# A decoder layer on eight cores: the first pass's conv, gates, turns and exponentials in another order

### What is the reference?

```python
def layer(x, lru_buf, h0, pool_buf, ffn_buf, start, ...weights...):
    h = rmsnorm(x, norm1_g)
    z = jnp.einsum('bsd,de->bse', h, w_in)          # (1024 -> 512 zx, 512 zg, 512 zp)
    zx, zg, zp = z[..., :D_LRU], z[..., D_LRU:2 * D_LRU], z[..., 2 * D_LRU:]
    xc, new_lru_buf = causal_dwconv(zx, lru_buf, lru_conv_w, lru_conv_b)   # 4 taps
    hl, h_last = rg_lru(xc, h0, lru_wa, lru_ba, lru_wx, lru_bx, lru_lambda)
    lru_out = hl * jax.nn.gelu(zg)
    pool_out, new_pool_buf = pool_mixer(zp, pool_buf, pool_w, pool_scale, start)
    x = x + jnp.einsum('bse,ed->bsd', jnp.concatenate([lru_out, pool_out], -1), w_out)
    u = jnp.einsum('bsd,df->bsf', rmsnorm(x, norm2_g), ffn_up)
    uc, new_ffn_buf = causal_dwconv(u, ffn_buf, ffn_conv_w, ffn_conv_b)    # 3 taps
    x = x + jnp.einsum('bsf,fd->bsd', jax.nn.gelu(uc[..., :D_FF]) * uc[..., D_FF:], ffn_down)
    return x, ...

def rg_lru(x, h0, wa, ba, wx, bx, lam):
    r = sigmoid(x @ wa + ba)                         # per head of 64
    i = sigmoid(x @ wx + bx)
    log_a = -8 * r * softplus(-lam)
    a = exp(log_a)
    # h[t] = a[t] * h[t-1] + sqrt(1 - a[t]^2) * i[t] * x[t], as a scan
```

### What does the change do?

In the first pass only (and at the start of the second):

- VectorE does the sample's copy, three prompt taps, three sample taps and the cast of one chunk before it goes to the next; before, each step ran over all four chunks. The gates' elementwise products (f1) of chunks 0 and 1 come ahead of the first normed tile, those of 2 and 3 behind it.
- TensorE's gate products stand among the pool's block; the turns of the next four tiles and the bands stand among the gate's block and behind it.
- ScalarE's order follows: tanh among the pool's outputs, squares, turned tiles' copies, gelu and pool outputs mixed. The four exponentials (decay) of the first pass move into the second, one ahead of each conv copy.
- GpSimd issues w_out's load ahead of the fourth tile's norm statistics, no longer behind it.
- The order of PSUM banks follows. In the start-up, the second of two copies moves behind one square.

```diff
@@ def number_zx(k):
-                use_bank(("win", k, c), "v_tap", 8 + c + 1)
+                use_bank(("win", k, c), "v_tap", 3 * c + 3)
@@ GpSimd
-                        for j in n1:
+                        for j in n1[:3]:
                             rstd1(j)
                         e.dma_start(out=w_out_bf, in_=w_out_v[:, :, :]).then_inc(s["in_wout"], 16)
+                        rstd1(n1[3])
@@ TensorE (the order of banks changes in the same way)
-                        for j in N1_OF[0]:
-                            zp_mm(j)
-                        for i in range(4, 8):
-                            w_in_mm(k, i)
+                        zp_mm(0)
+                        zp_mm(1)
+                        gates_mm(k, (0,))
+                        zp_mm(2)
+                        gates_mm(k, (1,))
+                        zp_mm(3)
+                        gates_mm(k, (2, 3))
+                        w_in_mm(k, 4)
+                        w_in_mm(k, 5)
                         n1_turn(n1[0])
-                        gates_mm(k)
+                        w_in_mm(k, 6)
                         n1_turn(n1[1])
+                        w_in_mm(k, 7)
+                        band_mm(0)
                         n1_turn(n1[2])
+                        band_mm(1)
                         n1_turn(n1[3])
-                        for j in N1_OF[0]:
-                            band_mm(j)
+                        band_mm(2)
+                        band_mm(3)
@@ ScalarE
                 n1_sq(1)
+                n1_sq(2)
                 n1_out(0)
-                n1_sq(2)
+                n1_sq(3)
                 n1_out(1)
-                n1_sq(3)
...
                     for c in range(4):
+                        if k == 1:
+                            decay(0, (c,))
                         conv_id(k, c)
                     if k == 0:
-                        for j in N1_OF[0]:
-                            zp_out(j)
+                        zp_out(0)
+                        zp_out(1)
+                        gates(k, (0,))
+                        zp_out(2)
+                        gates(k, (1,))
+                        zp_out(3)
+                        gates(k, (2,))
                         n1_sq(n1[0])
+                        gates(k, (3,))
                         n1_sq(n1[1])
+                        gz_out(k, 0)
                         n1_sq(n1[2])
-                        gz_out(k, 0)
-                        n1_sq(n1[3])
                         gz_out(k, 1)
                         n1_out(n1[0])
+                        n1_sq(n1[3])
                         gz_out(k, 2)
+                        n1_out(n1[1])
                         gz_out(k, 3)
-                        gates(k, (0, 1))
-                        n1_out(n1[1])
-                        gates(k, (2, 3))
+                        pool_out(0)
                         n1_out(n1[2])
+                        pool_out(1)
                         n1_out(n1[3])
-                        decay(k)
-                        for j in N1_OF[0]:
-                            pool_out(j)
+                        pool_out(2)
+                        pool_out(3)
@@ VectorE (sample_taps and cast's part for k == 0 go)
+                def first_conv(c):
+                    bk = bank_of(("win", 0, c))
+                    q.wait_ge(s["a_cid"], c + 1)
+                    e.tensor_copy(out=zxs[:, c, :, 3:3 + LS], in_=as3(bk[:, P0:P0 + NSAMP])).then_inc(s["v_zxs"], 1)
+                    q.wait_ge(s["p_set"], 1)
+                    for j in (2, 1, 0):
+                        sh = 3 - j
+                        if j < 2:
+                            q.wait_ge(s["v_tap"], 3 * c + 2 - j)
+                        o_ = acc[c][:, sh:P0]
+                        e.scalar_tensor_tensor(out=o_, in0=bk[:, 0:P0 - sh], scalar=vcol(V_CW, j * 4 + c), in1=o_, op0=ALU.mult,
+                                               op1=ALU.add).then_inc(s["v_tap"], 1)
+                        q.wait_ge(s["v_zxs"], c + 1)
+                        if j < 2:
+                            q.wait_ge(s["v_stap"], 3 * c + 2 - j)
+                        o_ = as3(acc[c][:, P0:P0 + NSAMP])
+                        e.scalar_tensor_tensor(out=o_, in0=zxs[:, c, :, j:j + LS], scalar=vcol(V_CW, j * 4 + c), in1=o_, op0=ALU.mult,
+                                               op1=ALU.add).then_inc(s["v_stap"], 1)
+                    q.wait_ge(s["v_tap"], 3 * c + 3)
+                    q.wait_ge(s["v_stap"], 3 * c + 3)
+                    e.tensor_copy(out=xcb[c], in_=acc[c]).then_inc(s["v_xcb"], 1)
...
                     if k == 0:
                         for c in range(4):
-                            q.wait_ge(s["a_cid"], c + 1)
-                            e.tensor_copy(out=zxs[:, c, :, 3:3 + LS], in_=as3(bank_of(("win", 0, c))[:, P0:P0 + NSAMP])).then_inc(s["v_zxs"], 1)
-                    taps(k)
-                    if k == 0:
-                        sample_taps()
-                    cast(k)
+                            first_conv(c)
+                    else:
+                        taps(k)
+                        cast(k)
...
                     if k == 0:
-                        for j in n1:
-                            n1_xn(j)
-                        f1(k)
+                        f1(k, (0, 1))
+                        n1_xn(n1[0])
+                        f1(k, (2, 3))
+                        n1_xn(n1[1])
+                        n1_xn(n1[2])
+                        n1_xn(n1[3])
```

More of the change, by code:

```diff
@@ L271, in build_program @@
         if k == 0:
-            for j in N1_OF[0]:
-                number_zp(j)
-            number_zg(k, range(4))
+            number_zp(0)
+            number_zp(1)
+            number_gates(k, (0,))
+            number_zp(2)
+            number_gates(k, (1,))
+            number_zp(3)
+            number_gates(k, (2, 3))
+            number_zg(k, (0, 1))
             number_n1(n1[0])
-            number_gates(k)
+            number_zg(k, (2,))
             number_n1(n1[1])
+            number_zg(k, (3,))
+            number_band(0)
             number_n1(n1[2])
+            number_band(1)
             number_n1(n1[3])
-            for j in N1_OF[0]:
-                number_band(j)
+            number_band(2)
+            number_band(3)
             continue
@@ L1025, in gates, with decay @@
                         act(tr[c][:, 0:L], bank_of(("gate", k, c, "a"))[:, 0:L], AF.Tanh, scale=0.5, bias=dcol(D_HBA, c)).then_inc(s["a_tanh"], 1)
-                def decay(k):
+                def decay(k, cs=(0, 1, 2, 3)):
                     L = seg_len(k)
-                    for c in range(4):
+                    for c in cs:
                         q.wait_ge(s["a_tanh"], 8 * k + 2 * c + 2)
@@ L1225, in taps @@
                             e.scalar_tensor_tensor(out=o_, in0=i_, scalar=vcol(V_CW, j * 4 + c), in1=o_, op0=ALU.mult, op1=ALU.add).then_inc(s["v_tap"], 1)
-                def sample_taps():
-                    for j in (2, 1, 0):
[L1229 to L1236, removed]
+                def first_conv(c):
[3 more added lines that the diff above has]
+                    q.wait_ge(s["p_set"], 1)
+                    for j in (2, 1, 0):
+                        sh = 3 - j
[13 more added lines that the diff above has]
+                    e.tensor_copy(out=xcb[c], in_=acc[c]).then_inc(s["v_xcb"], 1)
                 def cast(k):
@@ L1240, in cast, with f1 @@
                         q.wait_ge(s["v_tap"], 12 * k + 8 + c + 1)
-                        if k == 0:
-                            q.wait_ge(s["v_stap"], 8 + c + 1)
-                        else:
-                            q.wait_ge(s["pe_gate"], 8 * (k - 1) + 2 * c + 2)
+                        q.wait_ge(s["pe_gate"], 8 * (k - 1) + 2 * c + 2)
                         e.tensor_copy(out=xcb[c][:, 0:seg_len(k)], in_=acc[c][:, 0:seg_len(k)]).then_inc(s["v_xcb"], 1)
-                def f1(k):
+                def f1(k, cs=(0, 1, 2, 3)):
                     L = seg_len(k)
-                    for c in range(4):
+                    for c in cs:
                         q.wait_ge(s["a_tanh"], 8 * k + 2 * c + 1)
```

### What did one profiled run look like?

How to read it: one execution, slowest core, us unless ns; L and a number is a source line. 1 busy time by engine, 2 the same in 40 slices (tenths; PEclk the granted TensorE clock), 3 DMA queues, 4 the chain that set the end, 5 groups by cost and what they waited for, 6 DMA issues and landing times.

```text
span 780.2 us, 11376 instructions; the slowest of 8 cores (766.1 to 780.2 us)
## 1 busy us (share of the span) xinstructions
PE 732.7 (94%) x3720; PEld 361.6 (46%) x3720; DVE 497.0 (64%) x733; ACT 372.4 (48%) x605; POOL 248.2 (32%) x263
## 2 busy tenths in 40 slices
PE   1878799999899899999999999999999999999995
PEld 0334344444444455555555555555555444444442
DVE  2365859795868988788888888788785042222222
ACT  4379857765655455555555555565553021110111
POOL 5062041503125454354354344244245010000000
PEclk9998888888889999999999999999999999999998
DMA  9987476645995456264264153153136853333321
GB/s 198 179 251 142 89 188 183 166 92 135 167 245 142 130 51 77 37 82 43 40 82 36 19 55 36 21 55 33 23 54 133 153 157 113 108 109 109 108 81 54
DMA packets 77161, 81.41 MB, mean 104 GB/s; under 512 B 31247, under 2 KB 61583, under 8 KB 77086
## 3 DMA queue, kind: packets, MB, share of 16 engines
q1 hardware_dynamic: 41630, 56.13, 26.8%
q0 software_dynamic: 35472, 24.55, 26.3%
HBM read 79.30 MB, written 19.32 MB: 126 GB/s over the span
## 4 chain that ended last, share of the span: by engine, by line
PE 82%; DVE 5%; DMA 5%; issue 4%; ACT 3%; DVEq 0%; POOL 0%; ACTq 0%; SPq 0%; POOLq 0%
PE ps L887 34%; PE ps L941 23%; PE ps L881 9%; PE ps L865 9%; PE ps L781 5%; DMA sb_arena<-w_in 4%; ACT sb_arena L962 3%; DVE sb_arena L1277 2%; PE ps L804 1%; DMA sb_xa<-xp 1%; DVE sb_arena L1341 1%; PE ps L792 0%; DVE sb_arena L1259 0%; DVE sb_arena L1225 0%; DVE sb_arena L1193 0%
## 5 line engine op out<-in xcount | busy, mean ns | idle before, releaser
L1341 DVE SCALAR_TENSOR_TENSOR sb_arena<-ps,sb_vecs,sb_arena 128x832 f32<-128x832 f32 (+4 forms) x384 | 284.8, 774 | 63.5 <-ACT sb_arena L962 53.3
L887 PE MATMUL ps<-sb_H,sb_xa 128*128 128x418 bf16 (+1 forms) x1536 | 274.6, 339 | 2.1 <-DVE sb_arena L1361 2.1
L962 ACT ACTIVATE sb_arena<-ps,sb_vecs 128x512 f32<-128x512 f32 (+3 forms) x164 | 151.7, 929 | 163.7 <-PE ps L887 134.6
L887 PEld LDWEIGHTS ps<-sb_H,sb_xa 128*128 128x128 bf16 x1536 | 150.2, 98 | 124.6 <-issue 2.5
L962 ACT ACTIVATE sb_arena<-sb_arena 128x832 f32<-128x832 f32 (+5 forms) x126 | 103.1, 833 | 191.0 <-DVE sb_arena L1397 157.2
L633 POOL TENSOR_TENSOR sb_arena<-sb_arena 128x832 bf16<-128x832 f32 (+1 forms) x72 | 125.2, 1739 | 191.7 <-ACT sb_arena L962 152.2
L588 POOL TENSOR_SCALAR sb_stats<-sb_stats 128x1 f32<-128x1 f32 x51 | 17.6, 345 | 257.4 <-ACT sb_arena L962 256.8
L881 PE MATMUL ps<-sb_H,sb_xa 128*128 128x512 bf16 x384 | 86.6, 379 | 0.0
L781 PE MATMUL ps<-sb_H,sb_arena 128*128 128x451 bf16 (+4 forms) x320 | 73.9, 395 | 7.5 <-ACT sb_H L962 3.1
L1397 DVE TENSOR_TENSOR sb_arena<-ps,sb_arena 128x1024 f32<-128x1024 f32 x17 | 20.8, 1224 | 92.5 <-PE ps L941 92.5
L941 PE MATMUL ps<-sb_arena 128*128 128x512 bf16 x340 | 78.9, 379 | 0.0
(11 more groups left out here) (77 smaller groups left out, 516.6 us busy)
## 6 DMA issues: line engine op xcount, KB each, us to landing
sb_xa<-ffn_up POOLq DMA_DIRECT2D x24, 512.0 KB, 10.9
x1s<-sb_arena SPq DMA_DIRECT2D x17, 512.0 KB, 5.5
sb_arena<-x1s SPq DMA_DIRECT2D x17, 512.0 KB, 5.4
y<-sb_arena SPq DMA_DIRECT2D x17, 512.0 KB, 3.8
sb_xa<-xp SPq DMA_DIRECT2D x16, 512.0 KB, 8.2
sb_arena<-xp SPq DMA_DIRECT2D x16, 512.0 KB, 5.1
sb_arena<-ffn_down POOLq DMA_DIRECT2D x5, 512.0 KB, 15.1
sb_arena<-w_in POOLq DMA_DIRECT2D x2, 1024.0 KB, 26.9
```

The lines of the kernel that those rows point to most:

```text
L887: ins = e.matmul(bk[:, SLOT_AT + n0 * i:SLOT_AT + n0 * i + UP_N[i]], lhsT=wt[:, kc, :], rhs=H[:, kc, c0 + n0 * i:c0 + n0 * i + UP_N[i]], s ...
L962: return e.activation(out=out, in_=in_, func=func, **kw)
L1341: e.scalar_tensor_tensor(out=o_, in0=i_, scalar=vcol(V_FCW, a * 48 + ch), in1=o_, op0=ALU.mult, op1=ALU.add).then_inc(s["v_ut"], 1)
```

### What were the times without the change?

| | |
|---|---|
| time, median of 3 runs | 776.12 us (774.42 to 782.3) |
| the profiled execution's own time | 781.78 us |
| its span, slowest core (core 5) | 780.2 us |
| spans of the eight cores | 766.1 to 780.2 us |
| TensorE busy | 732.7 us (94%) |
| VectorE busy | 497.0 us (64%) |
| ScalarE busy | 372.4 us (48%) |
| GpSimd busy | 248.2 us (32%) |

### Did it help?

Faster: a run takes 0.86% less time than it did.

| | before | after |
|---|---|---|
| time, median of 9 runs | 775.93 us (774.42 to 798.81) | 770.05 us (767.55 to 771.41) |
| ratio | 1 | 0.9914, 95% interval 0.9892 to 0.9936 |
| profiled span, slowest core | 780.2 us | 767.4 us |

The change is faster by 0.86%, 6.7 us of 776. Slow runs, such as the one of 798.81 us, are left out of every ratio. The two profiled spans differ by more because in the profile of before cores 4 and 5 had a granted clock of 0.81 from 70 to 215 us, which no other core had.

The account below looks back on a forecast made before the run. The first pass was taken as serial, bound first by w_in's gate-column load. 4.9 us of tanh less block delay and two pool outputs gave 4.4 us, VectorE's chain about 5 us, reaching the end nearly whole: 771 us, range 766 to 777.

Parts of the forecast that it names:

- A chunk of the conv: First pass, VectorE: each conv chunk finished alone in about 3 us, first cast near 31.5 us, last near 41 us.
- The gate's block was put 0.2 to 0.5 us later: First pass, TensorE: some gate products and tanh fall after w_in's landing, delaying the block by 0.2 to 0.5 us.
- The last turned tile: End of first pass: done near 56.8 us in place of 61.2 us, 4.4 us gained; pass two's first product waits for it.
- 4.9 us of tanh: First pass, ScalarE: eight tanh taken out of the tail behind the gate's block, 4.9 us.
- two pool outputs: First pass, ScalarE: two pool outputs now ahead of the last turned tile, set against the tanh saving without a stated size.
- VectorE's chain in pass two: Pass two: this chain leads the rest of the pass and should gain about 5 us.
- The copies' end: Pass two's conv copies: exponentials alternate with them, the last at 64.5 us; before, copies were held until 67.28 to 69.9 us.
- Saved time was to reach the end nearly whole: First pass, about 28 to 70 us: a serial stretch ahead of long TensorE stages, so savings there reach the end nearly whole.
- The way to slower that the forecast named: ScalarE waits in order for late conv chunks or turned tiles; block and pass two 3 us later, 779 us; over 1% slower 0.07.

### Why was the prediction right, and where a term was mis-sized?

The main cause of the 0.86%: the first pass's gate products and tanh run before w_in's gate columns land, and the next tiles' turns (their transposes on TensorE) stand among the gate's block, the products with these columns. So TensorE no longer waits long for w_in (at most 0.73 us at the block, 1.34 to 3.90 us before) nor for the last turned tile (0.59 us, 1.79 before). Those two moves together, with the conv chunk by chunk that brings the casts ahead of the landing (done by 39.6 us, 45.3 before), took the kernel to 0.992 of before (0.9894 to 0.9946). With the gate products left behind the block and all the rest of the change kept it was 0.9985 (0.9972 to 0.9998), with the gate products moved and all the rest but the conv as before 0.9961 (0.9941 to 0.9981): 0.15% and 0.39% alone, 0.8% together.

- Forecast 771 us in 766 to 777, most likely within 1%: measured 770.05 us, ratio 0.9914. The number is right; some of the terms behind it are not.
- A chunk of the conv was to take about 3 us, so that most gate products fall ahead of w_in's landing: right. Chunks follow each other at 3.1 us, the casts are done at 30.3 to 39.6 us (forecast 31.5 to 41), and the gate's block starts at 42.54 us on core 5.
- The gate's block was put 0.2 to 0.5 us later, with w_in's landing as what starts it: not seen; it started at 41.7 us in the mean, 42.3 before. That landing moves by itself between cores (block starts of 40.7 to 44.6 us before), so a term of that size can't be read from one trace. But the landing no longer sets the start everywhere: four of eight cores did not wait for w_in at the block. With the start-up's old order put back, six cores did not wait, and the block and pass two started 1.6 us later (43.3 and 57.3 us in the mean); the ratio was 0.9904 (0.9881 to 0.9927), too wide to tell 1.6 us.
- The last turned tile was put at 56.8 us, 4.4 us gained: 56.3 us on the same core, and pass two's first product 5.1 us earlier in the mean of the cores. The sum is near, its terms are not, and that is in part luck. As the forecast states them, 4.9 us of tanh less 0.2 to 0.5 us of delay and less two pool outputs (1.08 us here) make 3.3 to 3.6 us; 4.4 us come out only with the pool outputs at nothing. The forecast also took the block at 8.45 us for granted. From the block's start to pass two the kernel before took 18.5 us; with the wait for w_in filled with useless products it took 17.2 us, with the block at 7.07 us on every core in place of 8.4 to 9.9 us on five of them. So of the 4.5 us gained there (18.5 to 14.0 us), 1.3 us is the clock, and 3.2 us the work that moved. This clock is the step that the forecast lacked, here and in pass two.
- The forecast put the gain in the first pass down to the gate products and their tanh, and gave the turns' place among the gate's block no term. With the turns left behind the gate's block, they waited 1.52, 1.22 and 0.80 us in a row for normed tiles on core 0, at a granted clock of 0.68; with the turns, the squares, the bands and two pool outputs moved too, the ratio went from 0.9961 to 0.992, about half of the gain.
- VectorE's chain in pass two was to gain about 5 us: the output projection starts 6.6 us earlier in the mean (5.9 us on core 5). The copies' end was forecast at 64.5 us and stood at 63.95 us. From pass two's first product to the output projection it is 32.5 us on all cores after and 34.0 us in the mean before. Of these 1.5 us, 1.0 us fits the two pool outputs (1.08 us) that now come before the last turned tile and not behind it, as the three cores that ran pass two's first 32 products at full clock took 33.5 us before; their place was not tried alone. The other 0.5 us is the clock: those 32 products took 6.3 to 9.2 us before, 6.29 us on every core after. That the exponentials alternate with the conv copies is worth nothing that shows: with them put back in the first pass the copies ended at 63.87 us and the ratio was 0.9909 (0.9883 to 0.9935).
- Saved time was to reach the end nearly whole: near. 6.6 us at the output projection are 5.9 us in the medians and 6.7 us by the ratio. In these two executions the first pass's output projection itself ran at full clock throughout on three cores before and on one after. TensorE's windows over that stretch, on core 3 of the kernel before and core 7 of the kernel after:

```profile
96.50:110.30 13.80, 13.80 (x65) 1.00 0.59 163
```

```profile
87.80:104.30 16.50, 16.50 (x64) 0.83 0.52 131
```

The same products take 13.8 us or 15.3 to 16.7 us; over the six cores of before that were not at 0.81 from 70 us on the mean is 14.6 us, over the eight of after 15.7 us. Whether the change gives back 1 us here stays open: in the changed kernel with the exponentials put back the mean was 14.8 us, and in the kernel before with the wait for w_in filled 15.4 us. Why the clock falls there was not tried.

- The way to slower that the forecast named, waits that pass on along ScalarE, did not show: from 37.55 to 63.95 us ScalarE's timeline on core 5 lists one wait, of 0.21 us. TensorE waited 1.48 and 0.92 us for normed tiles there, and with products of the gate's block between the turns that cost no clock (1.00 from 40.9 to 57 us on every core).

### What carries over to other kernels?

Price a block that stands behind a DMA wait at the clock it will have once the wait is filled, and look at several cores: here the same block took 7.07 or 9.85 us. When an engine's tail is cleared by moving work into a wait, see what the cleared tail waits for next, and put the remaining block between those waits; either move alone brought half of both or less. When a wait that hid an earlier delay is gone, ask again what sets the start: here the start-up's order, which w_in's landing had hidden, reached pass two. Moving the exponentials to another place in the same engine's queue, ahead of the same consumer, brought nothing.

### What did the runs show of the hardware?

- Fourteen products whose results are thrown away, put in a wait for a DMA, made the kernel 0.22% faster (0.9963 to 0.9993), as the following block then ran at full clock on all eight cores.
- The length of the wait alone does not decide the clock behind it. Of the cores of the kernel with the gate products behind the block, one waited 3.64 us for w_in and its 32 products took 7.39 us; another, with the exponentials put back, waited 2.23 us and took 9.08 us, while a third in that run waited 2.26 us and took 7.39 us.
- Pass two's start shows the same. In the kernel before, with and without the filled wait for w_in, and in the kernel with the gate products behind the block, TensorE waited 1.78 to 3.35 us for the last turned tile, and on 20 of these 24 cores the granted clock over the first 6.3 us of pass two was 0.52 to 0.78. In the changed kernel, and with the exponentials, the start-up or all three small parts (these two and w_out's load) put back, it waited 0.59 to 1.33 us, and the clock was 1.00 on all 32 cores. TensorE's work ahead of the wait differs too, so the wait's length was not tried alone.
- The load of w_in lands up to 3.9 us apart on the eight cores of one run (block starts of 40.7 to 44.6 us before, when all eight waited for it), and the kernel passes that on: pass two starts 6.5 us apart before, with up to 2.8 us of it from the slower block, and 1.6 us apart after, in an execution in which no core waited over 0.73 us.
